# Expert down matrices: a bf16 copy made in the mixer, or f32 rows gathered into bf16 tiles in the experts' stage

## What was changed

The f32 matrices come as two tensors, gate and up (8192 columns) and down (4096). The 128 converts cover gate and up alone, 8192 columns where there were 12288. The experts' stage gathers twice for a block: gate and up from the bf16 copy, and down from the f32 rows into a bf16 tile, the DMA converting on the way. The first gather waits for the up matmuls of the buffer's last user, the second for its down matmuls; the down matmuls wait for the second. The tiles take the same room as before.

```diff
-    wcat = din("wcat", [NE * 128, 12288])
+    w_gu = din("w_gu", [NE * 128, 8192])
+    w_dn = din("w_dn", [NE * 128, 4096])
...
-    wcat_bf = nc.dram_tensor("wcat_bf", [NE * 128, 12288], BF16)
+    wgu_bf = nc.dram_tensor("wgu_bf", [NE * 128, 8192], BF16)
...
             def convert(n):
                 e.wait_ge(s[f"wconv{n % 4}"], 16 * (n // 4))
-                e.dma_start(out=wcat_bf.ap()[n * 32:(n + 1) * 32, :], in_=wcat.ap()[n * 32:(n + 1) * 32, :]).then_inc(s[f"wconv{n % 4}"], 16)
+                e.dma_start(out=wgu_bf.ap()[n * 32:(n + 1) * 32, :], in_=w_gu.ap()[n * 32:(n + 1) * 32, :]).then_inc(s[f"wconv{n % 4}"], 16)
...
-        wbuf = [sb([128, 12288], BF16, f"wbuf{i}", stW) for i in range(NSTR)]
+        wgu = [sb([128, 8192], BF16, f"wgu{i}", stW) for i in range(NSTR)]
+        wdn = [sb([128, 4096], BF16, f"wdn{i}", stW) for i in range(NSTR)]
...
             def load_w(t):
                 b = block_of(t)
+                e.wait_ge(s["Up_pe"], max(0, t - NSTR + 1))
+                e.wait_ge(s[f"ld_w{t % NSTR}"], 16 * (t // NSTR))
+                e.indirect_dma_start(out=wgu[t % NSTR][:], out_offset=None, in_=wgu_bf.ap(), in_offset=bass.IndirectOffsetOnAxis(ap=woff_i[:, b:b + 1], axis=0),
+                                     bounds_check=wbnd, oob_is_err=False).then_inc(ld_w(t)[0], 16)
                 e.wait_ge(s["Y_pe"], max(0, 2 * (t - NSTR + 1)))
-                e.wait_ge(s[f"ld_w{t % NSTR}"], 16 * (t // NSTR))
-                e.indirect_dma_start(out=wbuf[t % NSTR][:], out_offset=None, in_=wcat_bf.ap(), in_offset=bass.IndirectOffsetOnAxis(ap=woff_i[:, b:b + 1], axis=0),
-                                     bounds_check=wbnd, oob_is_err=False).then_inc(ld_w(t)[0], 16)
+                e.wait_ge(s[f"ld_d{t % NSTR}"], 16 * (t // NSTR))
+                e.indirect_dma_start(out=wdn[t % NSTR][:], out_offset=None, in_=w_dn.ap(), in_offset=bass.IndirectOffsetOnAxis(ap=woff_i[:, b:b + 1], axis=0),
+                                     bounds_check=wbnd, oob_is_err=False).then_inc(ld_d(t)[0], 16)
...
             def down(t):
-                wb = wbuf[t % NSTR]
+                wb = wdn[t % NSTR]
+                e.wait_ge(*ld_d(t))
                 e.wait_ge(s["hidT"], t + 1)
```

More of the change, by code:

```diff
@@ L32 @@
 gb_pe gocol gt gu gv h1 h1_st0 h1_st1 h1_st2 hT_pe h_rs h_sq halo hid hidT idsT_pe kcast kt_pe ktm ld_const ld_fg ld_g1 ld_h0 ld_h1 ld_hp
-ld_hx ld_ids ld_r0 ld_r1 ld_r2 ld_s0 ld_s1 ld_w0 ld_w1 ld_w2 ld_w3 ld_wsp ld_x0 ld_x1 ld_x2 ld_xs0 ld_xs1 ld_xs2 ld_xs3 ld_xs4 ld_xs5 ld_y0
+ld_hx ld_ids ld_r0 ld_r1 ld_r2 ld_s0 ld_s1 ld_d0 ld_d1 ld_d2 ld_d3 ld_w0 ld_w1 ld_w2 ld_w3 ld_wsp ld_x0 ld_x1 ld_x2 ld_xs0 ld_xs1 ld_xs2 ld_xs3 ld_xs4 ld_xs5 ld_y0
 ld_y1 ld_y2 ld_y3 ld_y4 ld_y5 ld_y6 ld_y7 lg m_e nqa og out_st0 out_st1 out_st2 out_st3 plan plan_row plan_w plan_x q_halo q_pe q_tap qh_pe
@@ L1293, in ld_w, with ld_d @@
             return s[f"ld_w{t % NSTR}"], 16 * (t // NSTR + 1)
+        def ld_d(t):
+            return s[f"ld_d{t % NSTR}"], 16 * (t // NSTR + 1)
         def ld_xs(t):
@@ L1416, in gate @@
                 w = t % 2
-                wb = wbuf[t % NSTR]
+                wb = wgu[t % NSTR]
                 e.wait_ge(s["xsT"], t + 1)
@@ L1447, in down @@
                     for fc in range(4):
-                        ins = e.matmul(out=pf[4 + hf][:], lhsT=hidT[t % 2][:, fc * 128:(fc + 1) * 128], rhs=wb[:, 8192 + fc * 1024 + hf * 512:8192 + fc * 1024 + (hf + 1) * 512], start=(fc == 0), stop=(fc == 3))
+                        ins = e.matmul(out=pf[4 + hf][:], lhsT=hidT[t % 2][:, fc * 128:(fc + 1) * 128], rhs=wb[:, fc * 1024 + hf * 512:fc * 1024 + (hf + 1) * 512], start=(fc == 0), stop=(fc == 3))
                     ins.then_inc(s["Y_pe"], 1)
@@ L1608, in build, with rows_gu, rows_dn @@
     return nc
-def make_wcat(w_gate, w_up, w_down):
+def rows_gu(w_gate, w_up):
     g = w_gate.reshape(NE, 8, 128, 512).transpose(0, 2, 1, 3)
     u = w_up.reshape(NE, 8, 128, 512).transpose(0, 2, 1, 3)
-    gu = np.concatenate([g, u], axis=3).reshape(NE, 128, 8192)
-    dn = w_down.reshape(NE, 4, 128, 1024).transpose(0, 2, 1, 3).reshape(NE, 128, 4096)
-    return np.ascontiguousarray(np.concatenate([gu, dn], axis=2).reshape(NE * 128, 12288))
+    return np.ascontiguousarray(np.concatenate([g, u], axis=3).reshape(NE * 128, 8192))
+def rows_dn(w_down):
+    return np.ascontiguousarray(w_down.reshape(NE, 4, 128, 1024).transpose(0, 2, 1, 3).reshape(NE * 128, 4096))
 def kernel(**inputs):
@@ L1628 @@
         "b_router": np.concatenate([f("b_router_group")[0], f("b_router_expert")[0]]),
-        "wcat": make_wcat(f("w_gate")[0], f("w_up")[0], f("w_down")[0]), "final_g": f("final_g"),
+        "w_gu": rows_gu(f("w_gate")[0], f("w_up")[0]), "w_dn": rows_dn(f("w_down")[0]), "final_g": f("final_g"),
     }
```

## The program it belongs to

```python
xf = rms_norm(h + mixer).reshape(t, 1024)
experts, weights = top_2_of_one_group(xf)          # 32 experts
xb = x_pad[row_tok].reshape(n_blocks, 128, d)      # sorted by expert, padded to blocks of 128
def expert_block(args):
    xblk, e = args
    hid = silu(xblk @ w_gate[e]) * (xblk @ w_up[e])    # 1024 -> 512
    return hid @ w_down[e]                             # 512 -> 1024
yb = lax.map(expert_block, (xb, block_e))
```

## Where the time went without the edit

| what | us |
|---|---|
| time, median of 3 runs (lowest to highest) | 2518.97 (2510.18 to 2561.62) |
| profiled execution: its time / span of its slowest core | 2492.62 / 2491.1 |
| PE busy in the span | 1538.7 (62%) |
| DVE busy | 1122.9 (45%) |
| ACT busy | 913.5 (37%) |
| first and last start of a convert (L365) | 105.5 and 1432.3 |
| first and last gate matmul of the experts (L1423) | 1565.9 and 2277.0 |

### One profiled run, no edit

One profiled execution on the slowest core, in us unless ns is written; L12 is line 12 of the kernel. 1 busy time (PEld: TensorE's weight loads), 2 busy tenths in 40 slices (PEclk: granted clock), 3 DMA queues, 4 the chain that ended last, 5 costly groups with the idle time before them and its releaser, 6 DMA issues. The chain is left out here.

```text
span 2491.1 us, 36552 instructions; the slowest of 8 cores (2439.7 to 2491.1 us)
## 1 busy us (share of the span) xinstructions
PE 1538.7 (62%) x9878; PEld 777.1 (31%) x9878; DVE 1122.9 (45%) x2610; ACT 913.5 (37%) x1562; POOL 685.0 (27%) x921
## 2 busy tenths in 40 slices
PE   1677667788774675676664420678888879886000
PEld 0333333344342332333332210234344434442000
DVE  1566656677674564556553331122222222222666
ACT  4465645565554353344333220122222323232211
POOL 1011111132331221323131312234334443442333
PEclk9787878899887787878787765789899999998555
DMA  7388986899999999999999983885878664665997
GB/s 186 72 153 159 178 167 141 145 149 157 173 139 90 157 92 144 104 102 119 101 126 97 133 76 115 278 285 186 282 227 291 189 229 135 231 240 182 320 319 246
DMA packets 100900, 430.57 MB, mean 173 GB/s; under 512 B 34428, under 2 KB 35477, under 8 KB 92256
## 3 DMA queue, kind: packets, MB, share of 16 engines
q0 software_dynamic: 47792, 283.01, 57.8%
q1 hardware_dynamic: 43696, 120.06, 18.2%
q10 hardware_dynamic: 9216, 25.17, 6.7%
HBM read 644.66 MB, written 192.97 MB: 336 GB/s over the span
## 5 line engine op out<-in xcount | busy, mean ns | idle before, releaser
L1423 PE MATMUL pf<-wbuf,xsT 128*128 128x512 bf16 x760 | 200.9, 412 | 118.7 <-DMA wbuf<-wcat_bf,woff_i 70.4
L960 DVE SCALAR_TENSOR_TENSOR cacc<-pre,cw,cacc 128x512 f32<-128x512 f32 x288 | 216.5, 752 | 21.5 <-DVE cacc L960 0.8
L1351 POOL DMA_INDIRECT wbuf<-wcat_bf,woff_i x95 | 96.1, 1012 | 379.4 <-PE pf L1448 262.4
L1474 ACT COPY xsT<-ptr 128x1024 bf16<-128x1024 bf16 x95 | 96.2, 1012 | 268.1 <-PE ptr L1412 179.4
L426 PE MATMUL pf<-xT,wqk 128*128 128x512 bf16 x768 | 191.2, 394 | 2.7 <-issue 1.9
L1431 PE MATMUL pf<-wbuf,xsT 128*128 128x512 bf16 x760 | 186.8, 390 | 0.0
L1448 PE MATMUL pf<-wbuf,hidT 128*128 128x512 bf16 x760 | 179.5, 379 | 1.3 <-DVE hidT L1562 1.3
L490 PE MATMUL pf<-wvo,xT 128*128 128x512 bf16 x512 | 167.2, 486 | 0.1
L704 ACT COPY pre<-pf 128x512 f32<-128x512 f32 x96 | 56.0, 583 | 290.1 <-PE pf L426 272.9
L1562 DVE COPY hidT<-ptr 128x512 bf16<-128x512 bf16 x95 | 40.4, 425 | 269.3 <-PE ptr L1438 245.8
L1469 ACT ACTIVATE eg<-pf 128x512 f32<-128x512 f32 x95 | 56.7, 597 | 274.5 <-PE pf L1423 251.4
(11 more groups left out here) (260 smaller groups left out, 3236.6 us busy)
## 6 DMA issues: line engine op xcount, KB each, us to landing
wcat_bf<-wcat POOLq DMA_DIRECT2D x128, 768.0 KB
yc<-ytok SPq DMA_DIRECT2D x64, 512.0 KB, 19.4
xb<-x_pre SPq DMA_DIRECT2D x32, 512.0 KB, 8.2
xb<-x_main SPq DMA_DIRECT2D x32, 512.0 KB, 21.2
h1b<-x_main SPq DMA_DIRECT2D x32, 512.0 KB
h1buf<-h1b ACTq DMA_DIRECT2D x32, 512.0 KB, 30.7
hp<-h1buf SPq DMA_DIRECT2D x24, 512.0 KB, 13.6
out<-hp POOLq DMA_DIRECT2D x24, 512.0 KB, 8.9
```

Source lines behind the costliest of these rows:

```text
L960: e.scalar_tensor_tensor(out=ca[:], in0=p[:, t:t + 512], scalar=cw[:, t, ch:ch + 1], in1=ca[:], op0=ALU.mult, op1=ALU.add).then_inc(s["con ...
L1351: e.indirect_dma_start(out=wbuf[t % NSTR][:], out_offset=None, in_=wcat_bf.ap(), in_offset=bass.IndirectOffsetOnAxis(ap=woff_i[:, b:b + 1] ...
L1423: ins = e.matmul(out=pf[w][:], lhsT=xsT[w][:, kc, :], rhs=wb[:, kc * 1024:kc * 1024 + 512], start=(kc == 0), stop=(kc == 7))
L1474: e.copy(out=xsT[t % 2][:].rearrange("p c t -> p (c t)"), in_=ptr[0][:]).then_inc(s["xsT"], 1)
```

## Measured

Faster: a run takes 2.5% less time than it did.

The kernel after takes 2452.06 us (median of 3 runs, 2432.47 to 2464.68) where the kernel before took 2518.97: a ratio of 0.9745, 95% interval 0.9692 to 0.9797. So it is faster by 2.5%; the medians are 67 us apart, where 94 us had been forecast. Some executions are slowed on a part of the cores: ratios, and the times and core ends of the experiments, leave such executions out, and the table leaves out such cores (a dash). The profiled execution of before, 2492.62 us, is quicker than its three timed runs (2510.18 and more); that of after is the slowest of its three, 2464.68 us, with a span of 2463.1 us on core 1.

What follows compares the result with a forecast made beforehand. The prediction took the DMA engines to limit the mixer's main half. From 2519 us it took off 150 for the mixer and added 60 for the experts' stage, about 2429; it predicted 2425 us, between 2335 and 2510.

Steps and rivals of the forecast that it cites:

- The DMA engines as the mixer's limit: Main half of the mixer, 700 to 1400 us: DMA share 1.00 limits it; congestion costs some 158 us.
- The mixer's gain: Mixer: a third fewer converted bytes brings DMA below its limit and gives back 150 of 178 us.
- the pace of an earlier stretch: Mixer, 600 to 700 us: TensorE had 78.60 us of work in 100; at that pace 425.89 us takes 542.
- stalls at the mixer's end: Stalls up to the mixer's end: about 20 us, added to the 158 us of congestion.
- 290 had been reckoned: Converts in the mixer: a third less, 2.25 us times 128, frees about 290 us of DMA time.
- The stage's loss: Experts' stage: f32 down rows raise DMA time to 615 to 710 of 740 us; TensorE's weight wait grows by 60.
- Its upper bound: Experts' stage: 710 us of DMA time, with 9.2 us for each f32 down matrix at the converts' pace.
- helps a little: Experts' stage: the earlier gather of gate and up helps a little; no size was given.
- The way to the other side: Mixer, bound by its engine chain, gives back only 50 us; experts lose 120; near 2590 us. Slower by over 2%: 0.11.

## Looking back

### Why the prediction was right, and where its sizes were off

**Main cause.** The kernel became faster, by 2.5%, because a third fewer bytes were converted in HBM during the mixer. Each convert shared the DMA engines with the mixer's own loads and stores, and the DMA share of the main half (700 to 1400 us) fell from 1.00 to 0.74 on core 1 and to 0.85 at most on the others. The mixer and the plan behind it ended 120 us earlier (first gate matmul at 1446.9 us instead of 1566.8, mean of the cores). The experts' stage gave 56 us back (697.2 to 753.0), since the f32 rows keep the DMA engines busy longer. 120 - 56, and 2 of the rest, is the 66 us by which the mean span fell. These figures come from one trace of each kernel and are good to some 25 us: over several runs the cores ended at 2491.8 us or later before and at 2397.8 after, in the mean, so the gain is rather larger than 66.

**The DMA engines as the mixer's limit: right.** With the same converts but bf16 rows for the experts, the first gate came at 1428.8 us and the kernel took 0.9409 of the time before. With all bytes converted again, it came at 1585.5. VectorE's wait until a store of normed rows had landed, 172.7 us a core, fell to 17.6 with the change. That wait was a sign and not the cause: the kernel before with a third tile for these rows took 1.0045 (0.9991 to 1.0098) of its time, and VectorE then waited 107.9 us for residual rows to arrive. The Trainium skill, "DMA: Bandwidth & Descriptors", section "Queues, rings and completion order", says that an engine takes turns between the queues that have work for it and finishes a whole packet before it switches. The store that waits behind converts agrees with that; no run here shows the switching itself.

**The mixer's gain: 150 us forecast, 120 measured.** The forecast took most of 178 us: 158 from the pace of an earlier stretch, and about 20 for stalls at the mixer's end, for which it had no row. The mis-sized term is the return to that pace, at which TensorE had 78.6 us of work in 100. It reached 66 in 100 after the change (461.85 in 700), and no more than 72 without any converts (432.93 in 600, DMA share 0.23). That pace was not to be had: without converts, the first gate came only another 41 us earlier. The 30 us between forecast and measurement are hardly more than what the traces are good to. A second size was off without harm: the converts gave back more DMA time than their third. One took 3.9 us of all engines instead of 6.8, some 370 us for the 128 of them where 290 had been reckoned. Packets that hold each other up less would explain it; no run shows that.

**The stage's loss: 60 us forecast, 56 measured, but made of two parts.** The queue's DMA time was put at 615 to 710 us; it measured 632 on core 1. (Its upper bound used 9.2 us for a down matrix at the converts' pace; 6.8 us for 0.786 MB landed make it 9.0.) The f32 rows alone cost more than the 60: with all matrices converted and the gathers split in two, exchanging the f32 down rows for bf16 ones shortened the stage on cores 6 and 7 from 740.0 to 647.5 us, by 92, and over the runs let the cores end 67 us earlier in the mean. Against that stands the split itself, which the forecast passed over as "helps a little": with two bf16 gathers the stage took 41 us less than with one (647.5 against 688.6, the same cores). The two make 51 us, and on these cores the stage grew by 51 with the change (688.6 to 739.2), so there the forecast came out near through two sizes that were off, which is luck. On cores 0 to 3, which hold the slowest core after the change, the size was near: by their ends the f32 rows cost 54 us and the split gave back 5. So the split alone left the kernel at 0.9991 of the time before (0.9956 to 1.0025), though cores 4 to 7 ended 49 us earlier. The trace fits with the gate and up gather being issued before the wait for the down matmuls instead of behind it, but no run tried the split without that order. The loss does not show as a wait for the down rows. On core 4 TensorE waits 130.2 us for gate and up rows, which GpSimd issues in turn with them on the same queue, and 53.8 us where the down rows are bf16.

**The way to the other side: not taken, but near.** The mixer gave back 120 and not 50, and the experts lost 56 and not 120. With all three matrices moved to f32 gathers the balance does tip: the stage grew to 939.7 us, and the kernel took 1.0247 of the time before.

What stays open: why core 1, the slowest in all three runs, gained only 68 us in the mixer of the profiled execution where the mean is 120. Had it gained as much as the mean, the slowest core would have been another. Before, the plan began within 14 us on all cores (1529.7 to 1543.8 us); after, within 90 (1371.3 to 1461.2, core 1 last).

### What to carry to other kernels

Work done ahead in the background is paid for by the stage that it runs beside: read that stage's DMA share and its waits for plain loads and stores before calling it free. Where the share was at 1.00, another buffer only moved the wait to the next transfer; fewer bytes shortened it. Move such work in parts: the first third was worth 120 us to the mixer for 56 us in the experts' stage, the rest only 41 more for 187.

### What the runs showed of the hardware that was not expected

- A gather that converts costs DMA time by more than what lands. On core 4 the queue of the stage moved 167.62 MB before and 166.65 MB after, and was busy 71.6% of 728 us and then 86.7% of 758 us, 521 and 657 us. Two gathers of bf16 rows took 522 us for 164.22 MB on core 6, so the second gather is not what costs. With everything gathered from f32, core 1 had 88.1% of 960 us, 846 us for 161.69 MB.
- TensorE waited for ScalarE's copies of the transposed rows on some of cores 0 to 3 (46.5 us on core 1 of before, 58.1 of after, 149.9 with all converts and two bf16 gathers) and hardly on cores 4 to 7 (at most 1.5 us), though the program is the same. The cause stays open.
- The split into two bf16 gathers, with the same bytes, let cores 4 to 7 end 49 us earlier and cores 0 to 3 only 5, so the kernel's time did not move.
